# Two heads' probabilities scaled in one GpSimd product instead of two column scalings

## The diff under test

The two scalings of a step, each 128x256 elements with one column of reciprocals as its scalar, become one product over both heads, 128x512 elements, whose second operand is the pair of reciprocals with each one repeated 256 times by a stride of zero. `tt` is GpSimd's `tensor_tensor`. Everything else is as it was.

```diff
                     pool.wait_ge(S["at_recip"], g0 + t + 1)
-                    for h in range(2):
-                        p = p_buf[:, t % 4, h, 0:256]
-                        inst = nc.gpsimd.tensor_scalar(p, p, tiny(RECIP, t, 4)[:, h:h + 1], None, ALU.mult)
-                    inst.then_inc(S["at_p"], 1)
+                    p = p_buf[:, t % 4, :, 0:256]
+                    tt(p, p, tiny(RECIP, t, 4)[:, 0:2].unsqueeze(2).broadcast_to([P, 2, 256]), ALU.mult).then_inc(S["at_p"], 1)
```

## The program it belongs to

```python
# first block, 8 heads, 512 tokens on a grid of 8 x 64; a query block sees 256 keys
s = jnp.einsum('brjqhd,brjkhd->bhrjqk', qb, kb).astype(jnp.float32) * (dh ** -0.5)
s = jnp.where(jnp.asarray(mask), s + bias[None], NEG_INF)
p = jax.nn.softmax(s, axis=-1).astype(v.dtype)
o = jnp.einsum('bhrjqk,brjkhd->brjqhd', p, vb)
...
# second block, 16 heads; a block of 128 queries sees 256 keys and one sink
p = jax.nn.softmax(jnp.concatenate([s, sink], axis=-1), axis=-1)[..., :-1]
o = jnp.einsum('bnkgqs,bnskd->bnqkgd', p.astype(vb.dtype), vb)
```

## Baseline

| what | before |
|---|---|
| median of three executions | 2962.15 us |
| the profiled execution | 2957.51 us, span 2955.7 us |
| TensorE busy | 2860.8 us, 97% of the span |
| GpSimd busy | 1366.8 us, 46% |
| GpSimd's scaling (L634) | 86.9 us in 96 instructions, 923 ns each |
| window 2460 to 2480 us, in the second attention | TensorE 20.00, VectorE 15.00, ScalarE 17.67, GpSimd 19.38 us busy of 20 |
| window 180 to 195 us, in the first attention | TensorE 15.00, VectorE 10.70, ScalarE 14.41, GpSimd 15.00 us busy of 15 |

### Profiler output for the unedited kernel

The page is one execution under the profiler, slowest core; times in us unless marked ns, Lnnn a source line. Parts: engine busy times, 40 slices in busy tenths (PEclk is TensorE's granted clock), DMA queues, the critical chain, the costliest instruction groups (busy, mean ns, idle before and its releaser), DMA issues.

```text
span 2955.7 us, 46831 instructions
## 1 busy us (share of the span) xinstructions
PE 2860.8 (97%) x19488; PEld 2322.4 (79%) x19488; DVE 976.5 (33%) x1447; ACT 947.1 (32%) x1102; POOL 1366.8 (46%) x1111
## 2 busy tenths in 40 slices
PE   8999999999999998899999999999999999999998
PEld 6758778888788886677887788887888877788886
DVE  3441342222312126335563412125111246331213
ACT  3243232222322226652342322224222237422222
POOL 5454444444444444343433444454444457444444
PEclk9999999999999999999999999999999999999999
DMA  5202222222222221441112222222222220122222
GB/s 192 96 15 100 85 88 98 100 100 96 90 100 99 88 104 64 174 169 50 65 37 79 72 100 99 100 100 86 100 95 91 100 98 22 71 86 100 97 88 86
DMA packets 43423, 271.64 MB, mean 92 GB/s; under 512 B 4832, under 2 KB 4960, under 8 KB 13824
## 3 DMA queue, kind: packets, MB, share of 16 engines
q1 hardware_dynamic: 40032, 252.64, 23.7%
q10 hardware_dynamic: 3232, 16.65, 1.4%
HBM read 254.59 MB, written 14.68 MB: 91 GB/s over the span
## 4 chain that ended last, share of the span: by engine, by line
issue 43%; POOL 31%; PE 22%; DVE 2%; ACT 0%; DVEq 0%; POOLq 0%; DMA 0%; SPq 0%; ACTq 0%
POOL w_lo L559 29%; PE ps L887 6%; PE ps L702 3%; PE ps L703 3%; PE ps L704 3%; POOL ybuf L634 1%; PE ps L844 1%; PE ps L799 1%; POOL x_res L670 0%; PE ps L876 0%; PE ps L771 0%; PE ps L863 0%; DVEq L1739 0%; DVE work L1742 0%; PE ps L911 0%
## 5 line engine op out<-in xcount | busy, mean ns | idle before, releaser
L559 POOL TENSOR_TENSOR w_lo<-w_raw,w_hi 128x512 fp32r<-128x512 f32 x876 | 1118.6, 1309 | 1348.5 <-ACT w_hi L1210 1348.5
L702 PE MATMUL ps<-act_hi,w_hi 128*128 128x512 f32 x2240 | 881.2, 393 | 32.4 <-DVE act_lo L1683 18.7
L703 PE MATMUL ps<-act_lo,w_hi 128*128 128x512 f32 x2240 | 875.9, 391 | 0.0
L704 PE MATMUL ps<-act_hi,w_lo 128*128 128x512 f32 x2240 | 875.3, 391 | 0.0
L1210 ACT CAST w_hi<-w_raw 128x2048 fp32r<-128x2048 f32 x219 | 418.0, 1909 | 1014.0 <-PE ps L704 986.9
L702 PEld LDWEIGHTS ps<-act_hi,w_hi 128*128 128x128 f32 x2240 | 422.6, 189 | 136.6 <-issue 37.3
L704 PEld LDWEIGHTS ps<-act_hi,w_lo 128*128 128x128 f32 x2240 | 422.9, 189 | 88.5
L703 PEld LDWEIGHTS ps<-act_lo,w_hi 128*128 128x128 f32 x2240 | 422.9, 189 | 87.8 <-issue 1.2
L702 PE MATMUL ps<-hid_hi,w_hi 128*128 128x512 f32 x1184 | 464.0, 392 | 8.8 <-POOL w_lo L559 8.1
L704 PE MATMUL ps<-hid_hi,w_lo 128*128 128x512 f32 x1184 | 461.6, 390 | 0.0
L703 PE MATMUL ps<-hid_lo,w_hi 128*128 128x512 f32 x1120 | 436.7, 390 | 0.0
(11 more groups left out here) (266 smaller groups left out, 2335.5 us busy)
## 6 DMA issues: line engine op xcount, KB each, us to landing
w_raw<-stream SPq DMA_DIRECT2D x223, 1024.0 KB, 4.8
spill<-work ACTq DMA_DIRECT2D x3, 2048.0 KB, 8.3
scratch<-spill SPq DMA_DIRECT2D x24, 256.0 KB, 4.2
work<-bias_in SPq DMA_DIRECT2D x1, 3072.0 KB, 17.2
work<-spill SPq DMA_DIRECT2D x12, 256.0 KB, 3.5
x_res<-x_in SPq DMA_DIRECT2D x4, 512.0 KB, 7.3
spill<-work ACTq DMA_DIRECT2D x2, 1024.0 KB, 5.2
spill<-area ACTq DMA_DIRECT2D x1, 2048.0 KB, 10.2
```

The lines of the kernel that those rows point to most:

```text
L559: inst = tt(w_lo[:, s, a:a + 512], w_raw[:, s, a:a + 512], w_hi[:, s, a:a + 512].bitcast(F32), ALU.subtract)
L702: mm(out, wh, hi[:, k, :], start=(k == 0) if begin is None else begin, stop=False)
L703: mm(out, wh, lo[:, k, :], start=False, stop=False)
L704: return mm(out, wl, hi[:, k, :], start=False, stop=end)
```

## Timing with the edit

The changed kernel takes 2958.05 us in the median of 20 executions (2953.5 to 2971.86), the kernel before 2965.07 us in the median of 20 taken beside them (2954.86 to 2974.86). The two medians are 7.0 us apart. The two profiled executions stand the other way round: 2964.57 us after, with a span of 2962.7 us, against 2957.51 us before.

The account below looks back on a forecast made before the run. The prediction took TensorE to set the pace in and behind both attentions. Gains of 2.3 us and 1.5 us at their ends, together 3.8 us, gave 2958.4 us, between 2954.5 and 2962.0 us.

Parts of the forecast that it names:

- TensorE sets the pace and GpSimd does not: Both attentions: both engines are busy almost always, but TensorE's own sequence of scores, transposes and value products sets the pace.
- the gain is little more than TensorE's waits for the scaling: Both attentions: TensorE's transposes waited for scaling 8 times in 48 steps, 4.8 us together; faster scaling returns little more.
- the product takes about 1.1 us: GpSimd, each step: one product of about 1.1 us replaces 1.85 us of scalings, some 36 us less over 48 steps.
- The rival: GpSimd's product takes 2030 ns, 0.2 us longer per step than two scalings; GpSimd sets the pace, some 2971 us; slower: 0.08.
- 2.3 us are won at the end of the first attention and 1.5 us at the end of the second: Ends of the attentions: a prompt product finishes near 204.9 and 2515.2 us, winning 2.3 and 1.5 us, together 3.8 us.
- GpSimd works off a backlog there: End of each attention: scores have ceased and GpSimd still works off late scalings; the 3.8 us gain lies there.
- the steps ahead of the last scores give nothing: Steps before each attention's end: scaling mostly came in time, so most of GpSimd's saved 36 us becomes idle time.

## Afterwards

### Why the prediction was right

The main cause of the 0.2% gain is that GpSimd is now done sooner with the last scalings of each of the two attentions. Behind the last scores, where a step of TensorE is shorter, TensorE used to wait for GpSimd's pairs of scalings, which followed 2.14 us apart in the first attention and 1.80 us in the second. From the last scores to the first product behind the attention, TensorE took 10.18 and 10.20 us before, 7.84 and 8.59 us after. With the single product in the last four steps of each attention alone, these ends were 7.85 and 8.58 us; with the product everywhere but there, 9.02 and 10.06 us.

- That TensorE sets the pace and GpSimd does not, although GpSimd was busy almost all the time: right up to the last scores. With no scaling at all the attentions took only 0.14 us less than with the product. With the product made twice, GpSimd's step became longer than TensorE's own, and the two attentions took 21.67 us more than with one. In the second attention GpSimd had been just at the edge, 1.80 us a step against TensorE's 1.83; in the first it was already the slower one, 2.14 against 2.03, and the 16 steps were over before TensorE had to wait much.
- That the gain is little more than TensorE's waits for the scaling, 4.8 us: right. The attentions became 4.12 us shorter in the two profiles, and with no scaling 4.26 us.
- That the product takes about 1.1 us, from a product of the same size with a repeated column: right in kind, and 1.04 us measured. The rival, a product as slow as another one of that size at 2.03 us, did not come: all 48 lay between 1.038 and 1.043 us. The Trainium skill, page "GPSIMD Engine Reference", section 3.1, puts an elementwise `tensor_tensor` of GpSimd at about 2.6 cycles an element and counts at 1.2 GHz; for 512 elements that makes an estimate of 1109 ns, and the 1040 ns of this trace are 6% less.
- That 2.3 us are won at the end of the first attention and 1.5 us at the end of the second, 3.8 us together: measured 2.34 and 1.61 us, and 4.12 us with the 0.17 us ahead of the last scores. The time forecast was 2958.4 us against 2958.05 measured, but that closeness is partly luck: it was taken from a median of three executions, 2962.15 us, while the median of twenty is 2965.07, and the gain of the whole program was forecast at 3.8 us and measured at 5.9.
- That GpSimd works off a backlog there: only half of the story. With the product in all steps but the last four, so that no backlog was brought along into these, the ends were still 1.18 and 1.47 us longer than with the product everywhere. In the second attention a backlog from earlier steps was worth 0.14 us of the 1.61. The 1.5 us had nevertheless been worked out rightly, from when the last scaling and the last product would end.
- That the steps ahead of the last scores give nothing: right for the profiled execution, but not in general. In the run that kept the two scalings in the first 12 of 16 steps, the first attention took 0.6 us longer to its last scores than with the product, with TensorE in GpSimd's pace of 2.14 us. That an execution of the kernel before can lose these 0.6 us too is an estimate, as only one of its executions was profiled; the change would then give 4.7 us.
- What stays open: the measured gain of 5.9 us (3.0 to 8.6) is above the 4.1 us that the two profiles show in the attentions, or the estimate of 4.7 us. Both lie inside the interval. No other gain was found, and the untouched RWKV mixer between the two attentions alone varied between 244.4 and 254.2 us from one profiled execution to another.

### What to carry to other kernels

When a helper engine is as busy as the one that sets the pace, look at how many waits it caused, not at how busy it was: 37 us less work for GpSimd were worth some 4 us, nearly all where the pipeline drains. At a pipeline's end the pacing engine's steps can become shorter, and a helper that has only just kept up then falls behind, so its last few steps are the ones worth making faster: 4 of 16 and 4 of 32 steps brought the whole gain at the ends. A stretch between two marks of one engine shows a gain of 2 us in a single profile; the time of the whole program, with executions 20 us apart, showed the gain only over many executions.

### What the runs showed of the hardware

Two scalings of 128x256 by a column took 923 ns each on GpSimd, 3.6 ns an element of the row; one product of 128x512 with the two columns repeated took 1040 ns, 2.0 ns an element. So the form with two tensor operands was the faster one by far. Another product of this size whose two operands are both repeated took 1053 ns, and one with two full operands 1266 ns; whether the repetition is the reason was not tested, and a further product of full operands took 2035 ns. The Trainium skill, page "GPSIMD Engine Reference", section 4.1, puts two-input elementwise operations of this engine at about twice VectorE's time and calls one-input ones "roughly line-rate"; here the scaling by a column, if it is counted as one-input, took longer for each element than the two-input product, and the measurement decides.
